# The experts' second weight matrices loaded from ScalarE's DMA queue instead of SyncE's

### What is the reference?

```python
def _moe(h, w_router, b_router, w1, b1, w2, b2):      # w1: 32 x 1024 x 2048, w2: 32 x 1024 x 1024, float32
    logits = (xf @ w_router + b_router).astype(jnp.float32)
    top_v, top_i = lax.top_k(logits, TOP_K)           # 4 of 32 experts for each token
    gates = jax.nn.softmax(top_v, axis=-1)
    ...
    def expert_block(args):
        xblk, e = args
        hcat = xblk @ w1[e] + b1[e]
        glu = jnp.minimum(hcat[:, :D_FF_EXPERT], SWIGLU_LIMIT)
        lin = jnp.clip(hcat[:, D_FF_EXPERT:], -SWIGLU_LIMIT, SWIGLU_LIMIT)
        act = (lin + 1.0) * glu * jax.nn.sigmoid(SWIGLU_ALPHA * glu)
        return act @ w2[e] + b2[e]
    ...
    return _rmsnorm(x + y, norm_final_g)
```

### What was edited?

ScalarE, which starts an expert's part with the waits for the activation, now first issues the two W2 chunks of the next expert on its own queue, each when its slot is free. SyncE issues only W1's chunks and all other loads as before. No bytes are added or removed. The last expert's W2 chunks and W2's first returns (chunks 10, 11) come whole and no longer in halves; of the chunks 12 to 15, the halved ones were 12, 14 and 15 and are now 12, 13 and 14.

```diff
-HALVED_RETURNS = [c for c in range(N_CHUNK_SLOTS, N_CHUNK_SLOTS + CHUNKS) if c != N_CHUNK_SLOTS + W1_CHUNKS - 1]
+HALVED_RETURNS = [c for c in range(N_CHUNK_SLOTS, N_CHUNK_SLOTS + CHUNKS) if c % CHUNKS < W1_CHUNKS - 1]
-LAST_HALVED = [(LAST_EXPERTS - 1) * CHUNKS + c for c in range(W1_CHUNKS - 1, CHUNKS)]
+LAST_HALVED = [(LAST_EXPERTS - 1) * CHUNKS + W1_CHUNKS - 1]
...
             for c in range(N_CHUNK_SLOTS, FIRST_CHUNKS):
+                if c % CHUNKS >= W1_CHUNKS:
+                    continue
...
             def load_expert(i, k, is_last=False):
                 e = sp.snap((i * UNROLL + (FIRST_EXPERTS + k)) % N_EXP)
-                for c in range(CHUNKS):
+                for c in range(W1_CHUNKS):
...
-            def expert(v):
-
+            def load_second_weights(v, first_chunk, e, step_is_first=False):
+
+                for c in range(W2_CHUNKS):
+                    slot = slot_of(first_chunk + c, step_is_first)
+                    sc.wait_ge(s["chunk_used"], v * (CHUNKS - 1) + (c + 1))
+                    sc.dma_start(chunk_slots[slot], chunk_source(W1_CHUNKS + c, e)).then_inc(chunk_full[slot], 16)
+
+            def expert(v, k=0, step_is_first=False, is_last=False):
+
+                if step_is_first and k < FIRST_EXPERTS - 1:
+                    load_second_weights(v, (k + 1) * CHUNKS + W1_CHUNKS, k + 1, True)
+                elif not is_last:
+                    k = -1 if step_is_first else k % UNROLL
+                    load_second_weights(v, (k + 1) * CHUNKS + W1_CHUNKS, sc.snap((v + 1) % N_EXP))
                 sc.wait_ge(s["glu_made"], v + 1)
...
                     for part in range(W2_SUB):
-                        if is_last and part == W2_SUB // 2:
-                            last_half_arrived(c2)
```

More of the change, by code:

```diff
@@ L277, in layer_program @@
             scatter_filled3 y_added0 y_added1 y_added2 y_added3 chunk_used b1_high b1_split f_sq f_std f_rstd
-            last_half0 last_half1 last_half2 f_made wr_scaled first_take0 gate_filled gated f_made_too f_weighted x2_normed_too""".split()
+            last_half0 f_made wr_scaled first_take0 gate_filled gated f_made_too f_weighted x2_normed_too""".split()
         s = {n: sem(n) for n in names}
@@ L349, in piece_source, with chunk_source @@
             return cols(a[w][0], HALF * int(name[2])), DC
+        def chunk_source(c, e):
+            k = c % CHUNKS
+            if k < W1_CHUNKS:
+                rows_ = a["w_e1"][0, e, k * W1_SUB * P:(k + 1) * W1_SUB * P, :]
+                return rows_.rearrange("(p i) n -> p (i n)", i=W1_SUB)
+            k -= W1_CHUNKS
+            rows_ = a["w_e2"][0, e, k * W2_SUB * P:(k + 1) * W2_SUB * P, :]
+            return rows_.rearrange("(p i) n -> p (i n)", i=W2_SUB)
         @block.sync
@@ L360, in load_half @@
                     raw_full[n % N_RAW_SLOTS], 16)
[L362 to L370, removed]
             def load_chunk(c, e, step_is_first=False):
@@ L817, in _ @@
             for k in range(FIRST_EXPERTS):
-                expert(k)
+                expert(k, k, True)
             sc.wait_ge(s["trips_made"], 1)
@@ L823, in _ @@
                 for k in range(UNROLL):
-                    expert(i * UNROLL + (FIRST_EXPERTS + k))
+                    expert(i * UNROLL + (FIRST_EXPERTS + k), k)
             for k in range(LAST_EXPERTS):
-                expert(n * UNROLL + (FIRST_EXPERTS + k))
+                expert(n * UNROLL + (FIRST_EXPERTS + k), k, is_last=k == LAST_EXPERTS - 1)
             A.preload_act_table(ACT.Sqrt)
```

### Where does the old version spend its time?

The page is one execution under the profiler, slowest core; times in us unless marked ns, Lnnn a source line. Parts: engine busy times, 40 slices in busy tenths (PEclk is TensorE's granted clock), DMA queues, the critical chain, the costliest instruction groups (busy, mean ns, idle before and its releaser), DMA issues.

```text
span 1212.8 us, 14023 instructions
## 1 busy us (share of the span) xinstructions
PE 1179.3 (97%) x5640; PEld 542.3 (45%) x5640; DVE 359.3 (30%) x725; ACT 273.0 (23%) x405; POOL 211.2 (17%) x68
## 2 busy tenths in 40 slices
PE   9999999999999999999999999999999999999996
PEld 8888898987333333333333333333333333233322
DVE  2762255024322222222222322222222222222223
ACT  6654445452111111111111111111111111111112
POOL 7986898840000000000000000000000000000000
PEclk9999999999999999999999999999999999999999
DMA  9654655679999999999999999999999999999995
GB/s 328 209 168 151 202 179 171 250 293 366 418 424 429 425 430 427 428 426 429 429 428 429 428 429 427 431 427 429 430 428 429 427 429 427 430 427 429 428 425 229
DMA packets 55632, 453.24 MB, mean 374 GB/s; under 512 B 7015, under 2 KB 7597, under 8 KB 29997
## 3 DMA queue, kind: packets, MB, share of 16 engines
q1 hardware_dynamic: 55232, 452.20, 90.5%
q10 hardware_dynamic: 364, 0.54, 0.1%
HBM read 451.68 MB, written 1.05 MB: 373 GB/s over the span
## 4 chain that ended last, share of the span: by engine, by line
PE 77%; DMA 12%; DVE 6%; ACT 2%; issue 2%; SPq 1%; POOL 0%; DVEq 0%; ACTq 0%
PE ps L1800 27%; PE ps L1847 17%; PE ps L1378 12%; DMA shared<-in_w_e 7%; PE ps L1770 4%; PE ps L1422 4%; DMA late<-in_w_e 4%; PE ps L1705 2%; PE ps L1831 2%; PE ps L1581 2%; DVE shared L1287 2%; DVE shared L1293 2%; ACT shared L804 2%; DVE shared L1298 1%; PE ps L1745 1%
## 5 line engine op out<-in xcount | busy, mean ns | idle before, releaser
L1800 PE MATMUL ps<-late,shared 128*64 128x512 f32 x1040 | 231.9, 596 | 3.3 <-DMA late<-in_w_e 2.3
L495 POOL TENSOR_TENSOR pairs<-raw,pairs 128x2048 fp32r<-128x2048 f32 x42 | 197.9, 4727 | 61.6 <-ACT pairs L582 61.6
L1253 DVE TENSOR_TENSOR rows<-ps,rows 128x512 f32<-128x512 f32 x132 | 82.0, 682 | 230.3 <-PE ps L1770 226.1
L1800 PEld LDWEIGHTS ps<-late,shared 128*64 128x64 f32 x1040 | 71.4, 137 | 150.9 <-issue 141.8
L1378 PE MATMUL ps<-pairs,hT 128*128 128x512 f32 x576 | 134.0, 391 | 0.2 <-POOL pairs L495 0.2
L804 ACT ACTIVATE shared<-shared 128x512 f32<-128x512 f32 x32 | 20.2, 630 | 487.4 <-DVE shared L1287 487.4
L1378 PEld LDWEIGHTS ps<-pairs,hT 128*128 128x128 f32 x576 | 107.3, 188 | 23.3 <-issue 0.7
L1847 PE MATMUL ps<-late,shared 128*64 128x512 f32 x496 | 113.3, 598 | 0.0
L1800 PE MATMUL ps<-shared 128*64 128x512 f32 x416 | 94.5, 596 | 3.2 <-DMA shared<-in_w_e 3.2
L582 ACT ACTIVATE pairs<-raw 128x2048 fp32r<-128x2048 f32 x42 | 80.4, 1918 | 63.0 <-PE ps L1378 36.0
L1287 DVE TENSOR_SCALAR shared<-ps 128x512 f32<-128x512 f32 x32 | 22.1, 691 | 233.3 <-PE ps L1800 233.3
(11 more groups left out here) (228 smaller groups left out, 981.2 us busy)
## 6 DMA issues: line engine op xcount, KB each, us to landing
late<-in_w_e SPq DMA_DIRECT2D x93, 2048.0 KB, 29.2
shared<-in_w_e SPq DMA_DIRECT2D x37, 2048.0 KB, 29.2
raw<-in_w_e SPq DMA_DIRECT2D x36, 2048.0 KB, 29.1
extra<-in_w_e SPq DMA_DIRECT2D x18, 2048.0 KB, 28.8
raw<-in_w_in SPq DMA_DIRECT2D x18, 1024.0 KB, 5.1
late<-in_w_e SPq DMA_DIRECT2D x6, 1024.0 KB, 41.7
raw<-in_w_xk SPq DMA_DIRECT2D x4, 1024.0 KB, 5.6
raw<-in_w_mix_out SPq DMA_DIRECT2D x4, 1024.0 KB, 5.1
```

The lines of the kernel that those rows point to most:

```text
L495: g.tensor_tensor(low, raw_half(m), high, ALU.subtract).then_inc(s["low_made"], 1)
L1253: V.tensor_tensor(rows[:, t, c], ps[:, SCATTER_BANKS[k], :], rows[:, t, c], ALU.add).then_inc(s[f"y_added{k}"], 1)
L1800: last = M.matmul(ps[64 * j:64 * j + 64, HIDDEN_BANKS[h], :], xeT[:, c % 2 * W1_SUB + part, j0:j0 + SLOTS], w[:, h * D + j * HALF:h * D + ...
```

### How long did it take before?

| | before |
|---|---|
| time, median of 3 | 1214.49 us (1214.26 to 1216.59) |
| the profiled execution's own time | 1214.5 us |
| its span | 1212.8 us |
| PE busy | 1179.3 us (97%) |
| DVE / ACT / POOL busy | 359.3 / 273.0 / 211.2 us |
| queue q1: bytes, share of 16 engines | 452.20 MB, 90.5% |
| HBM read, mean rate | 451.68 MB, 373 GB/s over the span |
| 2048 KB transfers of expert weights | 184, some 29 us from issue to landing |
| TensorE's granted clock | 0.998 of full speed |

### What was predicted before the run?

The prediction took the DMA engines, at 428 GB/s from about 310 us, to bound the kernel. It added 9.4 us (last expert) and 1.4 us (start), 10.8 us, to 1214.5 us: 1225.3 us, range 1217.5 to 1231.

### What happened to the run time?

New time over old: 1.0117, so slower.

| | before | after |
|---|---|---|
| time, median | 1214.88 us (1214.26 to 1216.59) | 1228.64 us (1227.49 to 1230.55) |
| span of the profiled execution | 1212.8 us | 1226.3 us |
| PE busy | 1179.3 us | 1180.6 us |
| queues of SyncE / ScalarE | 452.20 / 0.54 MB | 322.18 / 130.57 MB |

The ratio is 1.0117 (95% interval 1.0105 to 1.0129): 13.8 us slower. TensorE does the same work (its busy time grew by 1.3 us) and the bytes are the same, so of the 13.5 us that the span grew by, 12.2 us are TensorE's idle time.

The account below looks back on a forecast made before the run.

Parts of the forecast that it names:

- W2 overtaking W1: With engines shared evenly by two queues, W2 of the next expert lands ahead of most W1 needed sooner.
- a late landing in the last expert: W1's last half lands near 1197.5 us, 9.4 us after the 1188.1 us at which its second half was used.
- a later stream: At the start, the first return, now whole, waits 1.7 us, less about 0.3 us of closing gaps: +1.4 us.
- the DMA engines bound the kernel and a second queue adds nothing: From about 310 us DMA share is 1.01 at 428 GB/s; the stream was expected to end when it did.
- the strongest way to the other side: Two queues lift the rate by 1.5%, 13 us of the 887 us stream: about 1212 us; chance of faster 0.08.
- W2 lands within some 20 us of its issue: If the queues share evenly, both W2 chunks of the next expert land within some 20 us of issue.
- W1 arrives up to two chunks (9.8 us) later: W1 chunks still queued when W2 is issued land up to two chunks, 9.8 us, later.
- the lead absorbs this in the middle: In the middle experts the lead absorbs W1's lateness of up to 9.8 us; in the last expert nothing does.

### Why was the prediction right, and the term that was too small?

The change gave W2's loads to ScalarE, so that they ran on a second DMA queue beside W1's. It made the kernel 13.8 us slower (1214.9 to 1228.6 us); 1225.3 us had been predicted, in a range that held the result.

The main cause of the loss: the two queues share the same 16 DMA engines evenly (2.11 and 2.13 MB in the same 10 us), and so W2, issued last and needed last, overtook W1. The rate was 428 GB/s before and after, but W2 landed some 15 us after its issue instead of 29 (medians of the run), and each W1 chunk took a later place in the stream. The fourth W1 chunk of the last expert but one, the last that TensorE waits for, came 13.5 us later (its products start at 1171.86 us instead of 1158.36 us), and the way from there to the end was 54.4 us in both kernels. With W2 put ahead of the fourth W1 chunk on a single queue, in the last three experts alone, the kernel took 1225.1 us. With two queues that take chunks in turn, half of the chunks from ScalarE, it took 1219.0 us. So the order of arrival costs this, and not the second queue.

The forecast had the mechanism, W2 overtaking W1, and not the place where it would bind. Its sum was a late landing in the last expert, 9.4 us, plus 1.4 us for a later stream. That landing came nearly as forecast, the last half of W1 at 1198.5 us (issued at 1158.2 us, 40.3 us to landing) instead of 1197.5 us, but TensorE reached the half only at about 1201.6 us and did not wait. What set the time was the same effect an expert earlier, a little larger. That the predicted time lies within 3.4 us of the measured one is in part luck: two latenesses of like size, of which the one that was left out decided.

Point by point:

- That the DMA engines bound the kernel and a second queue adds nothing: right. The stream ended at 1197.1 us, against 1196.6 us.
- That the rate might rise by 1.5%, the strongest way to the other side: it did not, 428 GB/s in both. This agrees with the Trainium skill ("DMA: Bandwidth & Descriptors", Issuing engines are not separate DMA queues): whatever engine starts them, DMAs interleave on the same 16 engines.
- That W2 lands within some 20 us of its issue: right, 19.5 us at most.
- That the first loads as wholes shift the stream by 1.4 us: the direction is right, the size too large. The stream ended 0.5 us later in the changed kernel, and 0.7 us later with the halves alone changed. That kernel took 1215.6 us, 1.2 us more than before.
- That W1 arrives up to two chunks (9.8 us) later, and that this costs 9.4 us in the last expert: this term was mis-sized, and its place was wrong. It measured 13.5 us in all, 13.0 us without the shift of the stream, or 2.65 chunks of 4.9 us. Two are the W2 chunks of the same expert. The rest is W2 of the next expert, issued at 1161.99 and 1167.44 us while the fourth W1 chunk was still under way until 1171.82 us. From 1158 us to that landing ScalarE's queue moved 1.51 MB, all of it of the next expert, 0.72 of a chunk against the 0.65 asked for (packets, MB, share of the DMA engines):

```profile
q10 hardware_dynamic: 92, 1.51, 25.8%
```

The bound of two chunks left out that the late W1 chunk itself gives the next expert's W2 time to come in. The time from the chunk's landing to the stream's end gives the same: 7.8 chunks before, 5.2 after.
- That the lead absorbs this in the middle: only until 731 us. Then TensorE waits about 1.2 us an expert, where before the waits began at 1011 us. Once TensorE waits for one expert, it gains only 1.4 us on the stream in each expert that follows (29.4 against 27.97 us), so by this reckoning a fourth chunk as late in any of the last nine or so would delay the end; that one in the last but two does was seen in the run with one queue, the others were not tried. In the last expert TensorE waited for no weights, since it was itself late enough.

Issuing W2 later on ScalarE's queue did not bring the time back: 1227.5 us when it was issued after ScalarE's sigmoid, 1229.7 us when after its copy of the expert's output y. Neither differs from the changed kernel beyond the noise. In both the DMA engines fell to 414 and 404 GB/s between 420 and 500 us, and the streams of weights ended 1.8 and 4.5 us later than in the changed kernel. How much the order alone would have given in these two was not measured.

### What carries over to other kernels?

Where the DMA engines are busy all the time, a second queue moves no byte earlier on the whole; it only changes which bytes come first, and the queue with fewer loads outstanding gets its bytes ahead of the order of need, since both got the same share (2.11 and 2.13 MB in 10 us). Keep loads that are needed in one order on one queue, or deal them out evenly in that order, and before splitting them count how many chunks then stand ahead of the one that is waited for. In a stream that the consumer barely keeps ahead of, look for the last wait, not for the last load: what is late there passes to the end in full. Landing times from issue do not show an overtaking once the consumer waits, because the issues move with it; count what is left of the stream when the awaited chunk lands.

### What did the runs show of the hardware?

- ScalarE's queue is hardly slower to issue than SyncE's: each of its loads of W2 took 334 to 365 ns to issue, against a median of 333 ns on SyncE, and ScalarE's busy time was 273.0 us before and after.
- Two queues that both have work share the 16 DMA engines evenly: 2.11 and 2.13 MB from 729 to 739 us in the changed kernel, with one of them holding far fewer loads.
- A long wait costs more than itself. After the 11.53 us without weights in the run with one queue and W2 ahead, the granted clock was 0.67 in the stretch that follows, a mean over time at 2.4 GHz and at 1.2 GHz, and 16 matmuls took 5.48 us instead of 3.65:

```profile
1127.00:1139.00 12.00, 0.47 (x6) 0.04 (x2) 0.00 (x0) 0.00 (x0) 0.00 (x0) 0.73 1.01 427
1139.00:1144.50 5.50, 5.50 (x17) 1.62 (x18) 1.04 (x2) 0.63 (x1) 0.00 (x0) 0.67 1.01 429
```

- The waits of about 1.2 us an expert in the changed kernel left the granted clock at 1.00 from 731 to 1130 us; a wait of 3.21 us in the last expert of the run behind y was followed by a clock of 0.57 over 3.3 us.
